# Low parts of every weight slab on VectorE instead of half of them on GpSimd

### Which function is being tuned?

```python
def conv_ffn(x, norm, w_up, dw_w, dw_b, w_down):
    h = rms_norm(x, norm) @ w_up
    g = causal_dwconv(h[..., :D_FF], dw_w, dw_b)
    u = h[..., D_FF:]
    return (jax.nn.gelu(g) * u) @ w_down

def first_block(x, mem, ...):
    for layer in range(DEPTH):
        x = x + mixer_ab(x, ...)  if layer % 2 == 0 else x + conformer_conv(x, ...)
        x = x + cross_attn(x, mem, ...)
        x = x + conv_ffn(x, f_norm[layer], f_w_up[layer], f_dw_w[layer], f_dw_b[layer], f_w_down[layer])
    return rms_norm(x, final_norm)
# then second_block: windowed and dilated attention with gates, and a mixture of 32 experts
```

### Which lines change?

The function that says which slabs are VectorE's now takes all of them. The loops that count the semaphore of the low parts follow (12 instead of 6 in one turn of the feed-forward loop), the loader's unrolled ranges move by a turn, and around the convolution's layer norm VectorE's splits are written out one by one. `wl` of 149 slabs moves from GpSimd to VectorE; each now stands at the place in VectorE's order that a split call already had, except the few at `v1`.

```diff
 def by_vector(s):
 
-    return s < S0["about"] or split_no(s) % 2 == 0
+    return s < NSLAB
...
-            for s in range(1, 6 * RAW):
+            for s in range(1, 7 * RAW):
                 load(At(s))
...
-            early, late = S0["cw"] // RAW - 6, -(-(S0["cw"] + CW) // RAW) + 1
+            early, late = S0["cw"] // RAW - 7, -(-S0["f1"] // RAW) + 1
             with sp.Fori(0, early) as i:
                 for j in range(RAW):
-                    load(At(6 * RAW + j, RAW, i))
-            for s in range((early + 6) * RAW, late * RAW):
+                    load(At(7 * RAW + j, RAW, i))
+            for s in range((early + 7) * RAW, late * RAW):
                 load(At(s))
...
-                with G.loop(trips, {w_lo_p: 6, S("ffn_hid_lo"): 4}, S("ffn_hid_lo")) as i:
+                with G.loop(trips, {S("ffn_hid_lo"): 4}, S("ffn_hid_lo")) as i:
...
-                raised = {w_lo_v: 6, S("ffn_hidden"): 4, S("ffn_conv"): 4, S("vector_chain"): 32}
+                raised = {w_lo_v: 12, S("ffn_hidden"): 4, S("ffn_conv"): 4, S("vector_chain"): 32}
...
             tap_sums(12, CONV_C)
-            split(At(S0["v1"]))
-            split(At(S0["v1"] + 2))
+            for n in range(4):
+                split(At(S0["v1"] + n))
             dve.wait_ge(S("ln_mean"), 1)
...
             split(At(S0["v1"] + 4))
             norm_parts("ln", bank=1)
             norm_mean("ln", bank=1)
+            split(At(S0["v1"] + 5))
             norm_spread("ln", t[0][:], bank=1)
```

### Where does the old version spend its time?

One profiled execution on the slowest core, in us unless ns is written; L12 is line 12 of the kernel. 1 busy time (PEld: TensorE's weight loads), 2 busy tenths in 40 slices (PEclk: granted clock), 3 DMA queues, 4 the chain that ended last, 5 costly groups with the idle time before them and its releaser, 6 DMA issues.

```text
span 1621.0 us, 27124 instructions
## 1 busy us (share of the span) xinstructions
PE 1469.7 (91%) x10556; PEld 1177.1 (73%) x10556; DVE 826.8 (51%) x1615; ACT 594.1 (37%) x995; POOL 443.8 (27%) x241
## 2 busy tenths in 40 slices
PE   9999999999999999999999999999997656666687
PEld 7988998999999689899999888888953212222255
DVE  4973457777678754677776863768710000000001
ACT  4570454444453354544445333656320000000001
POOL 1400225555544142455555444212200000000000
PEclk9999999999999999999999999999999888788899
DMA  8564634655558453466552675344799999999997
GB/s 318 180 221 153 215 107 157 194 183 184 176 176 241 159 163 113 141 203 187 181 188 73 219 248 182 105 187 152 289 408 423 428 422 425 426 424 424 424 425 324
DMA packets 78246, 398.98 MB, mean 246 GB/s; under 512 B 8512, under 2 KB 11840, under 8 KB 66368
## 3 DMA queue, kind: packets, MB, share of 16 engines
q1 hardware_dynamic: 76848, 393.33, 66.1%
q10 hardware_dynamic: 1296, 4.23, 0.7%
HBM read 392.99 MB, written 1.05 MB: 243 GB/s over the span
## 4 chain that ended last, share of the span: by engine, by line
PE 62%; issue 28%; DVE 6%; ACT 1%; DMA 1%; POOL 1%; SPq 0%; DVEq 0%; POOLq 0%; ACTq 0%
PE pw L2251 13%; PE pw L2253 7%; PE acc L2244 5%; PE acc L2245 5%; PE acc L2246 5%; PE pw L2244 4%; PE pw L2246 3%; PE pw L2245 3%; PE acc L2258 3%; DVE wl L1369 2%; PE acc L2430 1%; PE pw L2389 1%; PE pw L2390 1%; PE pw L2391 1%; PE pw L2340 1%
## 5 line engine op out<-in xcount | busy, mean ns | idle before, releaser
L1258 POOL TENSOR_TENSOR wl<-raw,wh 128x1024 fp32r<-128x1024 f32 x149 | 368.4, 2473 | 593.6 <-ACT wh L808 590.6
L808 ACT ACTIVATE wh<-raw 128x1024 fp32r<-128x1024 f32 x326 | 342.2, 1054 | 287.2 <-PE pw L2253 91.6
L2251 PE MATMUL pw<-a_pair,wh 128*128 128x512 f32 x952 | 337.8, 398 | 4.6 <-POOL wl L1258 2.5
L1369 DVE TENSOR_TENSOR wl<-raw,wh 128x1024 fp32r<-128x1024 f32 x177 | 223.5, 1263 | 97.0 <-ACT wh L808 97.0
L2253 PE MATMUL pw<-a_pair,wl 128*128 128x256 f32 x952 | 266.6, 280 | 0.0
L2251 PEld LDWEIGHTS pw<-a_pair,wh 128*128 128x128 f32 x952 | 178.9, 188 | 47.0 <-DVE cf L1707 5.6
L2244 PE MATMUL acc<-yh,wh 128*128 128x256 f32 x672 | 192.0, 286 | 0.0
L2245 PE MATMUL acc<-yh,wl 128*128 128x256 f32 x672 | 190.1, 283 | 0.0
L2246 PE MATMUL acc<-yl,wh 128*128 128x256 f32 x672 | 190.1, 283 | 0.0
L2253 PEld LDWEIGHTS pw<-a_pair,wl 128*128 128x128 f32 x952 | 179.7, 189 | 0.0
L1269 POOL TENSOR_TENSOR small<-small 128x2 f32<-128x2 f32 x12 | 12.9, 1076 | 502.8 <-DVE small L2228 439.4
(11 more groups left out here) (383 smaller groups left out, 2758.4 us busy)
## 6 DMA issues: line engine op xcount, KB each, us to landing
raw<-in_stream SPq DMA_DIRECT2D x355, 512.0 KB, 3.6
raw<-in_experts SPq DMA_DIRECT2D x27, 2048.0 KB, 40.0
ring_w<-in_experts SPq DMA_DIRECT2D x18, 2048.0 KB, 32.9
ring_y<-in_experts SPq DMA_DIRECT2D x28, 1024.0 KB, 36.9
ring_a<-in_experts SPq DMA_DIRECT2D x10, 2048.0 KB, 35.1
early_e<-in_experts SPq DMA_DIRECT2D x9, 2048.0 KB, 38.4
ring_k<-in_experts SPq DMA_DIRECT2D x9, 2048.0 KB, 35.7
ring_b<-in_experts SPq DMA_DIRECT2D x10, 1024.0 KB, 34.6
```

Of the source, the lines that this page charges most:

```text
L808: A.done(act.activation(wh[:, s.base % SPLIT, :], raw[:, slot_of(s.base), :], ACT.Copy), w_hi)
L1258: G.done(pool.tensor_tensor(wl[:, s.base % SPLIT, :], raw[:, slot_of(s.base), :], wh[:, s.base % SPLIT, :].bitcast(F32), ALU.subtract), w_ ...
L1369: V.done(dve.tensor_tensor(wl[:, s.base % SPLIT, :], raw[:, slot_of(s.base), :], wh[:, s.base % SPLIT, :].bitcast(F32), ALU.subtract), w_lo_v)
L2251: pe.matmul(bank[:, 0:2 * T], wh[:, s.base % SPLIT, w], pair, start=start, stop=False, skip_group_check=True)
```

### How fast was the old version?

| what | value |
|---|---|
| time before, median of three | 1624.14 us |
| time of the profiled execution | 1622.81 us |
| its span | 1621.0 us |
| TensorE busy | 1469.7 us (91%) |
| VectorE busy | 826.8 us (51%) |
| ScalarE busy | 594.1 us (37%) |
| GpSimd busy | 443.8 us (27%) |

### What happened to the run time?

Slower: a run takes 2.2% more time than it did.

The changed kernel takes 1659.41 us (median of four runs) against 1623.12 us for the kernel before on the same chip: a ratio of 1.0218, 95% interval 1.0205 to 1.023. It is slower by 36 us. The span of the profiled execution grew from 1621.0 to 1655.0 us, by 34.0 us.

What follows compares the result with a forecast made beforehand. TensorE was taken to set the pace until about 1200 us, then the experts' transfers. Forecast: 1624 - 5 (waits given back) + 4 (feed-forwards) + 2 (norm) + 2 (attentions) = 1627 us, between 1614 and 1642 us.

Steps and rivals of the forecast that it cites:

- the narrow place: Feed-forward steps: VectorE's work grows from 5.0 to 8.5-8.8 us against TensorE's 8.53; 48 steps cost 4 us.
- slow case: VectorE needs the full 8.8 us in all 48 feed-forward steps, 13 us more, other chains unhidden: about 1642 us.
- GpSimd's departing splits: Low parts of weight slabs moved from GpSimd to VectorE: the 368 us leaving GpSimd were off the path.
- 5 us given back: TensorE's three waits for GpSimd's low parts, 2.6 and 2.5 us, plus 1 or 2 us from a norm's power.
- 4 us for norms and attentions: Splits in the convolution's layer norm chain, partly hidden, 2 us; single splits ahead of softmax in two attentions, 2 us.
- The end of the program, with the experts: Behind about 1200 us the experts' transfers set the pace, starting no earlier than the slabs before them are used up.
- unhidden norm and attention chains: Slow case's remainder: splits in the norm and attention chains show unhidden, within about 1642 us; no separate size given.

### Why was the prediction wrong?

**Main cause.** The change made VectorE the slowest engine of the feed-forwards. In each step of theirs it now makes three low parts of weight slabs (called splits here, 128x1024 each) beside the work on the gate and up products. From one hidden activation to the next it takes 9.2 to 9.6 us in 16 of the 23 distances of a feed-forward, and less only at its start and end, against TensorE's 8.53 us a step; TensorE waited for the difference. Each feed-forward, measured from its first hidden activation to its last, went from 189.3 to about 205.8 us, which is 33.0 us of the 34.0 us by which the profiled span grew. With half of the feed-forwards' low parts given back to GpSimd, and everything else left on VectorE, the kernel took 1622.09 us beside 1622.96 us for the kernel before. With all low parts on VectorE and one operation of 0.48 us (the convolution's third tap) taken out of its step, the kernel took 1632.34 us instead of 1659.41 (the kernel before took 1622.96 and 1623.12 us beside them).

**The step that failed: the size of VectorE's step.** The prediction saw the narrow place and named it: VectorE would be as long as TensorE, 8.5 to 8.8 us, at 0 to 0.2 us for each of 48 steps (8.8 less 8.53 is 0.27, which only its slow case used), and it took 4 us. The term measured 33 us. It was mis-sized in two ways.

- *The plain length was taken from the lower half of the range.* With both delays between the splits removed (ScalarE rounding earlier, and GpSimd's one operation there cut to 16 of its 256 columns), VectorE still needed 8.76 us, near the top of the 8.5 to 8.8 us. The prediction took off some 0.1 us for each overlap; around the three splits the operations do overlap by about 0.08 us in three places, but behind two of the splits the engine stands for 0.13 and 0.20 us, which more than makes up for it. This part is 2 x (195.4 - 189.3) = 12.2 us, close to what the prediction's own slow case gave to it (13 us).
- *A split was priced by its mean, 1.26 us, whatever runs beside it, and a wait for ScalarE between two splits was put at nothing.* Two of the three splits now stand back to back, and the one operation that GpSimd keeps in the step, the low part of the hidden activations, begins during the first and ends in the second. Alone, that operation takes 0.73 us; beside the splits it took 1.20 us, and the pair of splits 2.89 us, where it took 2.37 us with both delays removed. The prediction counted GpSimd's departing splits as off the path and did not ask what the operation that stays would meet. ScalarE's rounding came 0.30 us late for the second split, over the same stretch as the hold-up: rounding earlier alone gave 1657.97 us, a short GpSimd operation alone 1654.32 us, both 1637.12 us. The two delays together are 2 x (205.8 - 195.4) = 20.8 us; as they lie over each other, they have no separate prices.

The trace of the kernel before had the sign of the hold-up: the same operation of GpSimd took 0.73 us while VectorE stood idle (417.86 to 419.30 us), and 1.20 us beside a split of VectorE (timeline, start us and duration us).

```profile
409.04 1.22 DVE L1369 TENSOR_TENSOR wl<-raw,wh 128x1024 fp32r<-128x1024 f32 x1
409.66 1.20 POOL L1321 TENSOR_TENSOR yl<-hid,yh 128x256 fp32r<-128x256 f32 x1 [2.64 <-ACT yh L970]
...
418.69 0.73 POOL L1321 TENSOR_TENSOR yl<-hid,yh 128x256 fp32r<-128x256 f32 x1
```

**What held.** Outside the feed-forwards the terms were small, as predicted: 5 us given back and 4 us for norms and attentions were to come to -1 us, and the three stretches there show +1.6, +0.5 and -1.1 us. The 5 us did not appear as such. TensorE's three waits for low parts of weights from GpSimd, 5.1 us, went away, but two waits of 1.1 us for GpSimd's low part of the hidden activations came in, and the convolution stage kept its length. The end of the program, with the experts, moved with what stood before it, as said: from the last hidden activation to the end it took 752.3 us before and 751.2 us after.

**The range.** It ended at 1642 us because the slow case took a VectorE step of 8.8 us and some 6 us of unhidden norm and attention chains, for which the prediction gives no sum; nor is there one for its lower end, 1614 us. The case that came true, a step drawn out beyond 8.8 us by what ScalarE and GpSimd do between two splits, was not in it.

### What carries over to other kernels?

Before work moves to an engine "with room", lay out that engine's whole program for one turn of the tightest loop, with the gaps between dependent operations taken from the trace, and compare it with the leading engine's turn: 3% over (8.76 against 8.53 us, without the hold-up and the wait), in a loop of 48 turns, was 12 us here. VectorE's average busy share of 51% before the change said little of it: from 300 to 400 us, inside the first feed-forward, it was 72%, and 85% after. And look at what else runs during the moved operations: a small operation of a neighbour engine that was hidden before can land between two that now stand back to back. A wait that is taken away without gain may have covered another delay of about the same length; remove both before dropping either as a cause.

### What did the runs show of the hardware?

VectorE and GpSimd hold each other up, and the records show it as a longer operation, not as a wait. In the kernel before, a 128x256 operation of VectorE that reads and writes SBUF (the on-chip memory) ran beside GpSimd's splits, the low parts of weight slabs that GpSimd then made (timeline, start us and duration us):

```profile
465.85 2.75 POOL L1258 TENSOR_TENSOR wl<-raw,wh 128x1024 fp32r<-128x1024 f32 x1 [2.41 <-ACT wh L808]
...
467.36 1.39 DVE L1789 TENSOR_SCALAR t<-t 128x256 f32<-128x256 f32 x1 [0.58 <-ACT t L999]
```

It ended only after GpSimd's operation did (468.75 against 468.60 us). All eight of that line, in the kernel before (count, shortest, median and longest in ns):

```profile
L1789 DVE TENSOR_SCALAR t<-t x8: 296/2131/2203, 463.9 to 499.3; 128x256 f32<-128x256 f32 x8
```

and in the changed kernel, where GpSimd makes no low parts of weights:

```profile
L1789 DVE TENSOR_SCALAR t<-t x8: 293/293/294, 483.5 to 518.9; 128x256 f32<-128x256 f32 x8
```

The median is seven times shorter (and 294 ns when only the feed-forwards' low parts were given back to GpSimd), and yet the stretch between the feed-forwards, where this line lies, was no shorter (235.7 and 236.2 us).

The pair of VectorE's splits in a feed-forward step of the changed kernel is the same thing in small. GpSimd's low part of the hidden activations began at 409.59 us, during the first split (408.98 to 410.20), and lasted 1.20 instead of 0.73 us; the second split then ended 1.67 us after the first, 0.45 us more than its own 1.22. In that step a wait of 0.30 us for ScalarE lies in the same stretch, but with ScalarE rounding earlier, and no such wait, the pair took the same 2.89 us: GpSimd's operation is enough for it. The hold-up goes both ways. Cut to 16 of 256 columns, GpSimd's operation took 0.22 us alone but 0.68 us beside a split of 407.24 to 408.46 us, and ended 0.08 us after it:

```profile
407.86 0.68 POOL L1321 TENSOR_TENSOR yl<-hid,yh 128x16 fp32r<-128x16 f32 x1 [8.38 <-ACT yh L970]
```

The Trainium skill, page "SBUF — State Buffer", section "SBUF: two separate sides", says that the two engines share one pair of ports under an exclusive lock, held for a whole instruction, and that it concerns VectorE operations in a two-port mode, or with two SBUF inputs when GpSimd's operation reads SBUF. This case's traces agree for the splits: they have two SBUF inputs, GpSimd's operation reads SBUF, and the pair took 2.89 us, or 2.37 us with the short operation, ScalarE rounding earlier in both. The 128x256 operation, 2131 ns beside GpSimd's splits and 293 ns without, has one SBUF input, so by that rule it would have to run in a two-port mode; no run here shows its mode.
